# Order of the opening transfers in a fused layer: identity first, w_in ahead of x tiles 4 to 7 and the rope tables

**Profiler page.** The page is one execution under the profiler, slowest core; times in us unless marked ns, Lnnn a source line. Parts: engine busy times, 40 slices in busy tenths (PEclk is TensorE's granted clock), DMA queues, the critical chain, the costliest instruction groups (busy, mean ns, idle before and its releaser), DMA issues.

```text
span 1097.4 us, 13980 instructions; the slowest of 8 cores (1079.1 to 1097.4 us)
## 1 busy us (share of the span) xinstructions
PE 967.7 (88%) x4695; PEld 419.1 (38%) x4695; DVE 405.5 (37%) x473; ACT 516.7 (47%) x754; POOL 150.5 (14%) x97
## 2 busy tenths in 40 slices
PE   2099997999899999998666599999999899999996
PEld 1054432344333333332333244444444344444442
DVE  0235557746545555553655422211111122211011
ACT  3236645988599989995666411111111211111211
POOL 7445531000000000000000100000122100000122
PEclk9988886889899999998988699999999999999999
DMA  9964208981200000513994850553933255520232
GB/s 185 225 146 116 58 20 159 161 124 44 74 4 1 1 1 1 103 33 56 232 269 154 147 103 5 76 75 39 153 115 115 78 77 77 77 39 1 78 115 77
DMA packets 53525, 99.10 MB, mean 90 GB/s; under 512 B 3264, under 2 KB 31424, under 8 KB 53328
## 3 DMA queue, kind: packets, MB, share of 16 engines
q0 software_dynamic: 36704, 46.47, 28.9%
q1 hardware_dynamic: 16752, 51.73, 14.6%
HBM read 125.58 MB, written 16.78 MB: 130 GB/s over the span
## 4 chain that ended last, share of the span: by engine, by line
PE 75%; DMA 9%; ACT 7%; DVE 5%; issue 3%; SPq 0%; POOLq 0%; POOL 0%; ACTq 0%; DVEq 0%
PE ps L619 14%; PE ps L622 14%; PE ps L602 14%; PE ps L432 10%; PE ps L548 9%; PE ps L347 6%; ACT PT L709 5%; DMA win<-w_in 4%; DMA x1s<-p7x 3%; DVE denS L923 2%; PE ps L565 2%; PE ps L471 1%; DMA KTc<-krs 1%; DMA p7x<-x 1%; ACT h2T L731 1%
## 5 line engine op out<-in xcount | busy, mean ns | idle before, releaser
L709 ACT ACTIVATE PT<-ps 128x1024 bf16<-128x1024 f32 x288 | 284.2, 1023 | 42.8 <-PE ps L432 33.2
L548 PE MATMUL ps<-PT,Vt 128*128 128x512 bf16 x576 | 179.7, 394 | 0.5 <-ACT PT L709 0.5
L619 PE MATMUL ps<-h2T,wst 128*128 128x512 bf16 x704 | 168.0, 382 | 6.2 <-DVE p8o L1021 3.7
L759 ACT ACTIVATE sg<-ps 128x512 f32<-128x512 f32 x88 | 52.5, 597 | 243.7 <-PE ps L619 243.7
L622 PE MATMUL ps<-h2T,wst 128*128 128x512 bf16 x704 | 166.9, 380 | 0.0
L432 PE MATMUL ps<-QT,KT 96*128 96x512 bf16 x512 | 160.7, 397 | 6.7 <-DMA KTc<-krs 3.9
L602 PE MATMUL ps<-wdn,actT 128*128 128x512 bf16 x704 | 152.3, 379 | 2.3 <-DVE actT L1034 2.3
L1034 DVE TENSOR_TENSOR actT<-sg,ps 128x512 bf16<-128x512 f32 x88 | 60.5, 687 | 248.8 <-PE ps L622 244.4
L923 DVE RECIPROCAL denS<-ps 64x512 f32<-64x512 f32 x32 | 107.5, 3359 | 101.0 <-PE ps L548 100.8
L619 PEld LDWEIGHTS ps<-h2T,wst 128*128 128x128 bf16 x704 | 69.0, 98 | 90.5 <-issue 8.6
L602 PEld LDWEIGHTS ps<-wdn,actT 128*128 128x128 bf16 x704 | 68.7, 98 | 85.8 <-issue 3.2
(11 more groups left out here) (143 smaller groups left out, 690.6 us busy)
## 6 DMA issues: line engine op xcount, KB each, us to landing
wst<-w_gate POOLq DMA_DIRECT2D x10, 1024.0 KB, 12.0
wst<-w_up POOLq DMA_DIRECT2D x10, 1024.0 KB, 16.4
xst<-x SPq DMA_DIRECT2D x16, 512.0 KB, 6.0
wring<-w_ada POOLq DMA_DIRECT2D x4, 2048.0 KB, 18.5
p7x<-x SPq DMA_DIRECT2D x16, 512.0 KB, 6.0
x1s<-p7x SPq DMA_DIRECT2D x16, 512.0 KB, 7.5
p8x<-x1s SPq DMA_DIRECT2D x16, 512.0 KB, 3.9
out<-p8o SPq DMA_DIRECT2D x16, 512.0 KB, 2.9
```

The source lines that it names most:

```text
L548: m = e.matmul(pb(4 + u % 2), lhsT=Vt[:, kt, h, :], rhs=PT[i % 3][:, j * 512:(j + 1) * 512], start=kt == 0, stop=kt == 17)
L619: m = e.matmul(pb(gb), lhsT=wst[s][0][:, kc, fi * 128:(fi + 1) * 128], rhs=h2T[:, kc, tok:tok + 512], start=kc == 0, stop=kc == 7)
L709: e.activation(out=PT[i % 3][:], in_=pb2((i % 2) * 2), func=AF.Exp).then_inc(a_exp, 1)
L759: e.activation(out=sg[n % 2][:], in_=pb((n % 3) * 2), func=AF.Silu).then_inc(a_sg, 1)
```

**Timings so far.**

- time, median of 3: 1092.12 us (1091.98 to 1092.84)
- profiled execution, its own time: 1098.98 us
- its span (slowest core, of 1079.1 to 1097.4): 1097.4 us
- TensorE busy: 967.7 us (88%)
- ScalarE busy: 516.7 us (47%)
- VectorE busy: 405.5 us (37%)
- GpSimd busy: 150.5 us (14%)
- w_in on the chain that ended last: 4%
- granted TensorE clock of the cores: 0.94 to 0.967

**Computes.**

```python
mod = silu(c) @ w_ada + b_ada                    # (8, 6*1024)
sh_m, sc_m, gt_m, sh_f, sc_f, gt_f = split(mod, 6)
h_lat = rms_norm(x, g_pre_mix) * (1 + sc_m) + sh_m   # x: (8, 2048, 1024)
p_lat = h_lat @ w_in                             # w_in: (1024, 928)
u_f, q_a, kv_a, kr_raw = split(p_lat, [512, 768, 896])
h_ctx = rms_norm(ctx, g_pre_mix) * (1 + csc_m) + csh_m   # ctx: (8, 256, 1024)
p_ctx_kv = h_ctx @ w_in[:, 768:]
kr_l = axial_rope(kr_raw, row, col)              # rope tables: cos and sin
# norms of q_a and kv_a, their up-projections, attention, Fourier mixer,
# output projection, residual, SwiGLU follow
```

**Change tried.** The identity is issued ahead of the x tiles. After the small columns SyncE waits until w_in has landed, and only then issues x tiles 4 to 7 and the two rope tables. The loop issues tiles from 8 on, as before.

```diff
         e.dma_start(out=csil[:], in_=cvecc_d).then_inc(l_cvec, 16)
+        e.dma_start(out=ident[:], in_=ident_d).then_inc(l_ident, 16)
         for i in range(4):
             load_x(i)
-        e.dma_start(out=ident[:], in_=ident_d).then_inc(l_ident, 16)
         e.dma_start(out=gcols[:], in_=g4c_d).then_inc(l_small, 16)
         e.dma_start(out=bcols[:], in_=badac_d).then_inc(l_small, 16)
         e.dma_start(out=gqc[:], in_=gqc_d).then_inc(l_small, 16)
         e.dma_start(out=gkvc[:], in_=gkvc_d).then_inc(l_small, 16)
-        load_x(4)
+        e.wait_ge(l_win, 16)
+        for i in range(4, 8):
+            load_x(i)
         load_rope(0)
         load_rope(1)
         for ev in FRONT:
             kind = ev[0]
-            if kind == "t" and ev[1] + 5 < 18:
+            if kind == "t" and 8 <= ev[1] + 5 < 18:
                 load_x(ev[1] + 5)
```

**Estimate beforehand.** Bound by the opening transfers: of about 12 us freed at w_in nearly 2 stay, less 0.5 to 1 for TensorE's clock, leaving about 1.2 us gain. Forecast 1091.0 us, range 1088.2 to 1093.4.

**Outcome.** The kernel needs nearly the same time, 0.31% less.

With the change the kernel takes 1087.87 us (median of 10 runs), against 1092.48 for the kernel before (10 runs). The ratio is 0.9969 with a 95% interval of 0.9958 to 0.998, so 3.4 us less (2.2 to 4.6). The plain medians lie 4.6 us apart, at the upper end of that.

The account below looks back on a forecast made before the run.

Parts of the forecast that it names:

- Two gates 0.4 us apart: Opening stage: projections end at 62.2 us, wsh lands at 61.8; w_in freed by about 12 us, nearly 2 us stay.
- The same bytes have to pass by 61.8: Opening transfers: deferred 3.7 MB run beside wsh, which lands at 60 us (57 to 62); shift columns start at 60 to 60.5.
- The clock: TensorE after its wait of about 10 us for wsh: a longer slow-clock stretch may cost 0.5 to 1 us.
- The rival: Opening transfers: deferred ones outcompete GpSimd's queue, wsh at 62 to 63, slow clock 2 us longer, 1094 us; no separate chance.

**Why the prediction was right in kind and low in size.**

**The main cause.** The kernel is 3.4 us faster (ratio 0.9969, 0.9958 to 0.998) because wsh, the shift part of the modulation, on which TensorE waits last in the opening stage, lands earlier: at 58.1 us in place of 62.05, as the median of the cores. It does so because about 1.1 MB of x tile 8 and the rope tables, which the change holds back, now pass behind wsh: on core 3 SyncE's queue had moved 4.76 MB and not 5.85 when wsh landed, 3.1 us less of the DMA engines' time. It is not the early w_in. With the two rope tables alone put back ahead of w_in, w_in was still 7 us earlier than before, but 5.82 MB (core 3) passed ahead of wsh, wsh landed at 62.05 as before, the first rotary up-projection (the first product with w_q_b) began at 79.0 as before (75.8 with the change), and the mean of the cores' spans was 1086.0 us against 1086.1.

**Two gates 0.4 us apart.** I said that w_in's projections and wsh open the next step almost together, so that freeing w_in by 12 us would leave little. That was right. w_in lands at 38.6 (I said 37 to 39), the projections end at 49.2 (I said near 50), and TensorE then waits 10.1 us for wsh (I said about 10), all on core 3. A w_in that was 7 us earlier, with wsh as late as before, gained nothing. With wsh moved to the end of its queue and w_in as early as with the change, the first rotary up-projection came at 84.4 us and the mean of the cores' spans rose from 1086.1 to 1091.2.

**The same bytes have to pass by 61.8.** I wrote that, "except for what of ropes and tile 8 lands behind wsh", and put wsh at 60, between 57 and 62. The mechanism was right; the exception was worth more than I gave it. It was the term that was mis-sized: I expected 2 us, and measured 3.95 (62.05 to 58.1) in one profile and 2.75 (to 59.3) in the second. I had expected the rope tables near 61 and x tile 7 near 53. Tile 7 was there at 58.3, and it was scaled by 66.0, still ahead of its transpose at 74.5. The tables landed at 61.1 and 65.4 us on core 3 (20.5 and 24.3 us after their issues at 40.6 and 41.1), with tile 8 at 68.0: one table and more was behind wsh. The sum could have been made from engine time: before, SyncE's queue took 31.8% of 62.7 us for 5.85 MB, 3.4 us per MB; so each table or tile left behind wsh (0.52 MB) gives an estimated 1.8 us, and two of them about 3.6.

**The clock.** I took off 0.5 to 1 us for a slow stretch of TensorE made longer by the pause. The stretch is longer: on core 3 the granted clock is 0.66 in the pause and 0.50 (1.2 GHz) from 59.2 to 69.3, where before it was 0.50 from about 66 to 72. But what runs in it barely differs: from the start of the shift columns to the start of the product with their result it took 2.69 us and before 2.57, and the eight products of the first kr projection took 3.62 us in both. Something of the deducted size did get lost between the shift columns and the first rotary up-projection, 17.55 us in place of 16.6 as medians of the cores (17.25 in the second profile of the change), and mostly elsewhere, so that term came out by luck. Two places show it. On four of the eight cores VectorE's cast of the shift to bfloat16, for which TensorE waits, took 0.50 to 1.04 us, where before it took 0.17 to 0.18 on every core. Core 5, before and with the change:

```profile
L797 DVE CAST shb<-modc x1: 175/175/175, 65.9 to 65.9; 128x16 bf16<-128x16 f32 x1
L797 DVE CAST shb<-modc x1: 1037/1037/1037, 60.4 to 60.4; 128x16 bf16<-128x16 f32 x1
```

And VectorE now has to wait for the weights w_q_b and w_kv, which share the DMA engines with the held-back x and tables (4.3 us until 68.7 on core 3), so its rotary product (kr with the rope tables) behind them is late: TensorE stood 0.33 to 1.23 us for it on five of the eight cores, on none before (in the second profile of the change 0.39 to 1.17 us on three). A semaphore of its own for csc, the third load of that group, did not help, since w_kv itself landed at 68.4 then. No run took either away, so these prices are read from the traces, and why the cast is slow on some cores stays open.

**The rival.** I named as the other side that the deferred transfers would take more of the DMA engines than the GpSimd queue. Between w_in and wsh they moved 2.4 MB against 2.0, but in time of the 16 engines that is 8 us against 13 (38.7% and 66.0% of these 20.6 us on core 3), so the GpSimd queue kept the larger part, and wsh did not land later. By the Trainium skill, "DMA: Bandwidth & Descriptors", section "Issuing engines are not separate DMA queues", transfers that sync and gpsimd issue run in the end on the same 16 DMA engines and interleave. The traces agree: the two queues' shares add up to 99.5% before and 99.7% after, up to the landing of wsh.

**The sum.** The first rotary up-projection comes 3.15 us earlier (78.95 to 75.8; 2.9 in the second profile), and the time falls by 3.4 us (2.2 to 4.6), so within the noise nothing is given back later. I forecast 1091.0 us, a gain of about 1.2. The ratio applied to the 1092.12 us that I started from gives 1088.7, inside my range of 1088.2 to 1093.4; the plain median of 1087.87 lies 0.3 below it. So the gain was nearly three times the forecast one, and by the ratio it came out over 0.2% faster, to which I gave 0.28, and not within 0.2%, to which I gave 0.60; the range held the outcome near its edge. The identity had no part: with it alone moved, the ratio was 0.9981 (0.995 to 1.0011), and neither w_in, wsh nor the first rotary up-projection came earlier.

**What to carry to other kernels.**

Where all DMA engines are busy up to the last gate of the opening stage, as here, a new order of the transfers gained only what it moved behind that gate. Ask which bytes will not yet have passed when it opens, price them in engine time per MB (share times the length of the stretch, divided by the MB of that queue), and take that as the estimate; here it gave 3.1 us on core 3, where wsh came 3.5 earlier. Holding a transfer back was worth something only where more was held than slipped through before the gate: 3.7 MB held gave 3.4 us, 1.6 and 2.6 MB held gave nothing that shows, with 2.4 to 2.5 MB slipping through. And where two gates stood within half a microsecond, moving one of them by 7 us showed in the trace and not in the time.

**What I had not expected of the hardware.**

Transfers that GpSimd issues with a conversion from float32 to bfloat16 took 6.6 us of the 16 engines' time per MB written (67.7% of 62.7 us for 6.47 MB, core 3 of before), the plain float32 tiles of x and tables 3.4 us per MB (31.8% for 5.85 MB). Priced by bytes written, a megabyte of the one queue cost nearly two of the other.

VectorE's scaling of w_in into wp took 3.12 or 3.13 us on all eight cores with the change and 5.52 to 6.01 before: with the change GpSimd had nothing to do beside it, while before it was scaling tiles at the same time (on core 3 from 48.4 us on). With only the tables late, GpSimd scaled tiles again (from 42.5 us on), and the same work took 4.93 us on that core. That GpSimd's work is what slows it was not tried by itself.
